# Streamed weights in a ring of slots: two neighbouring units as one transfer of 2 MB

## The chip, the cores and the metric

The kernel runs on all 8 cores of one Trainium2 chip. Each core works on its own 32 of the 256 tokens and reads every weight for itself from its own copy in memory, so the cores exchange nothing. The metric is the device time in microseconds of the slowest core.

## What is computed

One layer of a streaming encoder on x of 256 x 2048 in float32. Cut to what matters:

```python
h = layer_norm(x, ln_in_g, ln_in_b)
z = h @ w_in                       # u_ssm, c_q, c_kv, k_r, g_attn, g_ssm
q = rms_norm(c_q) @ w_uq           # 16 heads, 128 + 64 (rope) each
kv = rms_norm(c_kv) @ w_ukv
attn = chunk_causal_attention(q, k, v)          # chunks of 64 tokens
y = gelu(s5_ssm(u_ssm, ...)); ssm = y * sigmoid(y @ w_glu)
merged = sigmoid(g_attn) * (attn @ w_proj_attn) + sigmoid(g_ssm) * (ssm @ w_proj_ssm)
h = layer_norm(ALPHA * h + merged @ w_out, ln_mix_g, ln_mix_b)
# PEER: 8 heads, top 16 of 128 + 128 product keys, so 128 experts for each token
expert, gate = product_key_top16(h @ w_pq, sub_keys)
y = sum_k gate * gelu(h . u_tab[expert]) * v_tab[expert]
out = layer_norm(ALPHA * h + y, ln_ffn_g, ln_ffn_b)
```

Two kinds of bytes make up the traffic of a core: the weight matrices, each read once, and the rows of `u_tab` and `v_tab` (8 KB each) that its 32 tokens choose, gathered by index: 32 x 128 rows from each of the two tables, 64 gathers of 128 rows.

## The kernel before

**The stream.** All weights are cut on the host into units of 128 x 2048 floats, 1 MB, laid out one after the other in the tensor `stream` in the order of use; the key-rope weights are a unit of half the size, `kr`. A plan in words (`PLAN`, turned into `STEPS` by `schedule()`) gives the order of units and of the small steps between them on TensorE; `UNITS` lists the 123 units. SP issues one transfer for each unit, in that order, each with 128 rows of 8 KB (L425 to L434).

**The ring.** A unit lands in a slot of 8 KB in each partition. There are `RING = 8` slots (`ring`), and `MORE = 6` further ones (`extra`) from unit `MORE_FROM = 50` on, when the tables of the state-space part (`powers`) are no longer needed. From `MORE_UNTIL` = 111, the first unit of the second peer block, new units take only the eight `ring` slots, and the other six go to the gathers first. `homes()` gives for each unit its slot (`HOME`), the unit that was in it before (`UNIT_BEFORE`), and the order in which the gathers take over the slots (`GATHER_HOME`, `LAST_UNIT`). It always takes a fresh slot, else the one used longest ago.

**What a transfer waits for.** On SP, before the issue of unit `u`:

```python
if UNIT_BEFORE[u] is not None:
    sp.wait_ge(s_used, UNIT_BEFORE[u] + 1)
elif HOME[u] == SLOTS - 1:
    sp.wait_ge(s_bu, EIGHTS)
elif HOME[u] >= RING:
    sp.wait_ge(s_carry, SC)
```

`s_used` counts the units that TensorE has used up. The extra slots wait for `s_carry` (the state-space carries are made) and the last of them for `s_bu`, the four `bu` steps, whose operand lies there. TensorE waits before each unit for the landing semaphore of its slot (`landed(u)`), which counts 16 for each transfer into that slot.

**What TensorE does with a unit.** For most stages it is four matmuls of 32 x 512 outputs (L1149; in the value stage L1143); for the `ssm` and `kv` stages eight of 128 x 512 (L1161, L1171). Between units stand the small steps: transposes, `bu` (L1274), scores, probabilities, the layer-norm gains (L1360), whose tables of 18 KB come by ScalarE's queue.

**The end of the stream.** The peer weights are four blocks of four units (units 107 to 122), each block two of the eight heads. After a block VectorE finds the top 16 of its keys, and GpSimd then issues gathers of the chosen rows, 128 rows each (L699), in an order in which u and v rows of the four blocks alternate. A gather of u rows is used by VectorE (L1075), one of v rows by TensorE (L1422). Two layer-norm steps and the output transfer (L436) end the program.

Of the kernel before, what the change touches and what calls it, by code (L numbers as in the profile page):

```python
# [32 lines left out]
P = 128  # L33
# [19 lines left out]
SW = 2048  # L53
# [9 lines left out]
RING = 8  # L63
# [107 lines left out]
MORE_UNTIL = UNIT[("peer", 1, 0)]  # L171


def homes():

    last, slots, before = [None] * SLOTS, [], []
    for u in range(NUNIT):
        fresh = [n for n in range(SLOTS) if last[n] is None and (n < RING or MORE_FROM <= u < MORE_UNTIL)]
        used = sorted((last[n], n) for n in range(RING if not MORE_FROM <= u < MORE_UNTIL else SLOTS)
                      if last[n] is not None)  # L180
        n = fresh[0] if fresh else used[0][1]
        slots.append(n)
        before.append(last[n])
        last[n] = u
    order = sorted(range(RING, SLOTS)) + sorted(range(RING), key=lambda n: last[n])
    return slots, before, order, last


HOME, UNIT_BEFORE, GATHER_HOME, LAST_UNIT = homes()
NTH_AT = [HOME[:u + 1].count(HOME[u]) for u in range(NUNIT)]  # L190

EARLY = {"valid": TT, "ln_in": 2 * KC, "dskip": SC, "quarter": 4}
UNITS_OF = {"ident": P, "fours": P, "twos": ROPE}
# [9 lines left out]
def build(nc, a, out):  # L203
    with ExitStack() as ctx:
# [3 lines left out]
        def at(name, kib, shape, dt=F32, more=0):  # L208
            return nc.alloc_sbuf_tensor_at(name, shape, dt, offset=BASE + int(kib * 1024) + more)
# [2 lines left out]
        acc, small, kvb, bub = bank[0:2], bank[2:4], bank[4:6], bank[6:8]  # L212


        ring = [at(f"ring{i}", 8 * i, [P, SW]) for i in range(RING)]
        xs = at("xs", 152, [P, STILES, 2, TO])
        x = at("x", 64, [P, TT, D])
        qr_rows = at("qr_rows", 64, [2 * TO, HEADS // 2 * ROPE])
# [9 lines left out]
        powers = at("powers", 96, [P, STILES, 2, P])  # L228
        u = at("u", 128, [P, TT, SSM])
        bbT = at("bbT", 136, [P, 2 * SC, P])  # L230
        extra = [at(f"extra{i}", 96 + 8 * i, [P, SW]) for i in range(MORE)]
        c_blk = at("c_blk", 144, [P, STILES, 2, 32])
        keysT = at("keysT", 144, [P, 2 * PH, NKEY])
        bb_rows = at("bb_rows", 152, [P, 2, SC, P])
# [149 lines left out]
        def part_of(block):  # L384
            return part[PART[block] % 2]

        slots = [*ring, *extra]

        def unit_slot(u):
            return slots[HOME[u]]  # L390

        def landed(u):
            return s_land[HOME[u]], 16 * NTH_AT[u]

        def slot(g):
            return slots[GATHER_HOME[g % SLOTS]]
# [16 lines left out]
        @block.sync  # L413
        def _(sp):
            for t in range(TT):
                sp.dma_start(x[:, t, :], a["x"][t]).then_inc(s_x[t], 16)
            sp.dma_start(early[:], a["early"]).then_inc(s_const, 16)
            sp.dma_start(ring[0][:], a["stream"][0]).then_inc(s_land[0], 16)
            sp.dma_start(bc_in[:], a["ssm_bc"]).then_inc(s_bc, 16)
            n = 0  # L420
            for u, (stage, b, p) in enumerate(UNITS):
                if UNIT_BEFORE[u] is not None:
                    sp.wait_ge(s_used, UNIT_BEFORE[u] + 1)
                elif HOME[u] == SLOTS - 1:
                    sp.wait_ge(s_bu, EIGHTS)  # L425
                elif HOME[u] >= RING:
                    sp.wait_ge(s_carry, SC)
                if u == 0:
                    n += 1
                elif stage == "kr":  # L430
                    sp.dma_start(unit_slot(u)[:, 0:KC * ROPE], a["kr"]).then_inc(s_land[HOME[u]], 16)
                else:
                    sp.dma_start(unit_slot(u)[:], a["stream"][n]).then_inc(s_land[HOME[u]], 16)
                    n += 1  # L434
            sp.wait_ge(s_rows, 2)
            sp.dma_start(out, res[:]).then_inc(s_outd, 16)  # L436
            sp.wait_ge(s_outd, 16)
# [1007 lines left out]
def stream(w):  # L1445

    w_in, w_uq, w_ukv = w["w_in"][0], w["w_uq"][0], w["w_ukv"][0]
    o_q = SSM
    o_kv, o_kr = o_q + LAT, o_q + 2 * LAT
    o_ga = o_kr + ROPE  # L1450
    o_gs = o_ga + D
    uq = w_uq.reshape(LAT, HEADS, NOPE + ROPE)
    ukv = w_ukv.reshape(LAT, HEADS, 2 * NOPE)
    stages = {
        "ssm": row_blocks(w_in[:, :SSM]), "q_lat": row_blocks(w_in[:, o_q:o_kv]),
        "kv": row_blocks(w_in[:, o_kv:o_kr]), "gate_a": turned(w_in[:, o_ga:o_gs], 4).reshape(-1, P, SW),
        "gate_s": turned(w_in[:, o_gs:], 4).reshape(-1, P, SW),
        "q_rope": halves(uq[:, :, NOPE:].reshape(LAT, HEADS // 2, 2, ROPE).transpose(0, 2, 1, 3).reshape(LAT, -1)),
        "q_nope": turned(uq[:, :, :NOPE].reshape(LAT, -1), 4).reshape(-1, P, SW),
        "q_abs": ukv[:, :, :NOPE].transpose(2, 1, 0).reshape(P, HG, SW).transpose(1, 0, 2),  # L1460
        "value": turned(ukv[:, :, NOPE:].reshape(LAT, -1), 4).reshape(-1, P, SW),
        "proj_a": turned(w["w_proj_attn"][0], 4).reshape(-1, P, SW), "glu": halves(turned(w["w_glu"][0], 2)),
        "proj_s": turned(w["w_proj_ssm"][0], 4).reshape(-1, P, SW), "out": w["w_out"][0].reshape(-1, P, SW),
        "peer": row_blocks(w["w_peer_q"][0]),
    }
    units = []
    for stage, b, p in UNITS:
        if stage != "kr":
            per = ROWS[stage][1] if stage in ROWS else 4
            units.append(stages[stage][b * per + p])  # L1470
    kr = w_in[:, o_kr:o_ga].reshape(KC, P, ROPE).transpose(1, 0, 2).reshape(P, KC * ROPE)
    return np.stack(units), kr


def context(core):
# [74 lines left out]
```

## Time and profile before

| | us |
|---|---|
| three runs | 612.93, 613.95, 612.50 |
| their median | 612.93 |
| the profiled execution | 611.94 |
| its span (slowest core, core 4) | 610.1 |
| spans of the eight cores | 605.9 to 610.1 |

The span runs from a core's first to its last instruction; the execution's own time is 1.8 us longer, as some time lies before and behind it. The page gives for each engine its busy time, for the DMA engines their busy share and GB/s in 40 slices, and for each queue its packets, bytes and share of the time of the 16 DMA engines. q1 is the queue of SP (the stream), q10 that of ScalarE (small tables, keys), q0 that of GpSimd (gathers); q8 and q14 fetch instructions.

### The profile page before, as it was taken

What the parts mean: (1) busy time and instruction counts of PE and PEld (TensorE: products, weight loads), DVE (VectorE), ACT (ScalarE), POOL (GpSimd) and SP (SyncE); (2) the same over time, 40 slices, a digit from 0 to 9 for tenths busy, and PEclk for the clock granted to TensorE, in tenths of its full rate; (3) what the DMA queues carried; (4) which work ended last, traced back from release to release, by engine and by line L of the source; (5) the groups of instructions that cost most, each with busy time, mean ns of one, the idle gap of its engine ahead of it and who ended that gap; (6) DMA issues with size and microseconds to landing.
All of it is one profiled execution on the core that took longest, in us unless ns stands there. A gap on an engine that the chain in (4) does not pass through costs nothing.

```text
span 610.1 us, 5643 instructions; the slowest of 8 cores (605.9 to 610.1 us)
## 1 busy us (share of the span) xinstructions
PE 387.4 (63%) x2152; PEld 150.6 (25%) x2152; DVE 217.8 (36%) x560; ACT 80.2 (13%) x152; POOL 205.5 (34%) x247
## 2 busy tenths in 40 slices
PE   0899689989899879786666558643106205303663
PEld 0543234346544335362110013222000000000000
DVE  6931000039795010100000022776997370173002
ACT  3601213000311343210010012101000000000000
POOL 2399898600055200000000000313536583485310
PEclk9999889999799979797965657765555655655556
DMA  8999999999999999999999999999999999999992
GB/s 253 327 345 342 341 327 335 341 338 344 338 337 316 346 341 347 344 334 330 341 338 347 345 326 335 334 343 338 343 332 340 336 338 342 344 327 341 342 322 80
DMA packets 28172, 200.72 MB, mean 329 GB/s; under 512 B 3401, under 2 KB 3529, under 8 KB 3826
## 3 DMA queue, kind: packets, MB, share of 16 engines
q1 hardware_dynamic: 18432, 131.89, 64.1%
q0 software_dynamic: 9216, 67.11, 32.3%
q10 hardware_dynamic: 498, 1.37, 0.7%
q8 instruction: 17, 0.28, 0.2%
q14 instruction: 9, 0.07, 0.0%
HBM read 200.10 MB, written 0.26 MB: 328 GB/s over the span
## 4 chain that ended last, share of the span: by engine, by line
PE 36%; DMA 29%; POOL 11%; DVE 10%; issue 10%; ACT 4%; DVEq 0%; POOLq 0%; ACTq 0%
DMA ring<-in_stream 11%; DMA extra<-in_stream 10%; PE bank L1161 9%; PE bank L1149 9%; POOL ring L699 7%; PE bank L1171 5%; DVE junk L1075 4%; POOL extra L699 4%; DMA extra<-in_experts_v,idx 3%; DMA ring<-in_experts_v,idx 2%; PE bank L1336 2%; PE bank L1251 2%; PE bank L1143 1%; PE bank L1320 1%; DMA prm<-in_ssm_prm 1%
## 5 line engine op out<-in xcount | busy, mean ns | idle before, releaser
L699 POOL DMA_INDIRECT extra<-in_experts_u,idx x18 | 30.0, 1669 | 201.3 <-DVEq L1064 177.0
L1422 PE MATMUL bank<-ring,wd 128*32 128x512 f32 x160 | 35.2, 971 | 50.8 <-DMA ring<-in_experts_v,idx 50.8
L1149 PE MATMUL bank<-ring,hT 128*32 128x512 f32 x376 | 56.0, 692 | 14.3 <-DMA ring<-in_stream 13.7
L1422 PE MATMUL bank<-extra,wd 128*32 128x512 f32 x96 | 23.2, 1060 | 64.1 <-DMA extra<-in_experts_v,idx 64.1
L1161 PE MATMUL bank<-ring,hT 128*128 128x512 f32 x128 | 58.3, 610 | 2.3 <-DMA ring<-in_stream 2.3
L1075 DVE SCALAR_TENSOR_TENSOR junk<-ring,h_rep 128x2048 f32<-128x2048 f32 x14 | 32.1, 2292 | 40.4 <-DMA ring<-in_experts_u,idx 39.4
L699 POOL DMA_INDIRECT ring<-in_experts_v,idx x20 | 36.1, 1807 | 25.4 <-issue 23.5
L1075 DVE SCALAR_TENSOR_TENSOR junk<-extra,h_rep 128x2048 f32<-128x2048 f32 x18 | 41.3, 2294 | 9.2 <-DMA extra<-in_experts_u,idx 8.5
L820 DVE TENSOR_TENSOR ssm_m<-bank,bb_rows 128x512 f32<-128x512 f32 x16 | 10.3, 684 | 67.3 <-PE bank L1251 67.2
L1161 PEld LDWEIGHTS bank<-ring,hT 128*128 128x128 f32 x128 | 24.3, 194 | 34.3 <-issue 33.1
L699 POOL DMA_INDIRECT ring<-in_experts_u,idx x14 | 15.1, 1082 | 30.5 <-issue 25.7
L680 POOL TENSOR_TENSOR xs<-z_own,turns 128x512 f32<-128x512 f32 x4 | 5.1, 1269 | 59.9 <-DVE z_own L877 59.9
L1422 PEld LDWEIGHTS bank<-ring,wd 128*32 128x32 f32 x160 | 3.9, 135 | 82.5 <-DMA ring<-in_experts_v,idx 54.8
L1422 PEld LDWEIGHTS bank<-extra,wd 128*32 128x32 f32 x96 | 2.5, 139 | 84.4 <-issue 31.3
L1149 PE MATMUL bank<-ring,mixT 128*32 128x512 f32 x72 | 16.4, 1004 | 10.4 <-DMA ring<-in_stream 9.7
L699 POOL DMA_INDIRECT extra<-in_experts_v,idx x12 | 15.5, 1288 | 21.0 <-issue 18.6
L1149 PEld LDWEIGHTS bank<-ring,hT 128*32 128x32 f32 x376 | 10.6, 117 | 37.9 <-issue 24.8
L1149 PE MATMUL bank<-extra,mixT 128*32 128x512 f32 x56 | 12.7, 996 | 9.2 <-DMA extra<-in_stream 9.2
L974 DVE SCALAR_TENSOR_TENSOR res<-res,bank 128x512 f32<-128x512 f32 x1 | 0.7, 689 | 49.9 <-PE bank L1149 49.9
L605 ACT ACTIVATE wgt<-dot 128x8 f32<-128x8 f32 x4 | 0.8, 208 | 130.1 <-DVE junk L1075 130.1
L883 DVE BATCH_NORM_STATS2 stats<-bank 128x6 f32<-128x512 f32 x1 | 0.7, 700 | 47.6 <-PE bank L1422 47.6
L620 POOL TENSOR_TENSOR tab_m<-powers,lam_pw 128x16 f32<-128x16 f32 (+6 forms) x14 | 10.2, 728 | 21.7 <-DVEq L760 20.5
(311 smaller groups left out, 629.9 us busy)
## 6 DMA issues: line engine op xcount, KB each, us to landing
ring<-in_stream SPq DMA_DIRECT2D x93, 1024.0 KB, 23.2
extra<-in_stream SPq DMA_DIRECT2D x29, 1024.0 KB, 30.8
x<-in_x SPq DMA_DIRECT2D x2, 1024.0 KB, 8.0
bc_in<-in_ssm_bc SPq DMA_DIRECT2D x1, 1024.0 KB, 15.2
keysT<-in_keysT ACTq DMA_DIRECT2D x1, 1024.0 KB, 11.0
ring<-in_kr SPq DMA_DIRECT2D x1, 512.0 KB, 21.3
ring<-in_experts_v,idx POOLq DMA_INDIRECT x20, 15.1
extra<-in_experts_u,idx POOLq DMA_INDIRECT x18, 15.0
```

The source lines that it names most:

```text
L620: pool.tensor_tensor(m0, c, pc, ALU.mult)
L699: pool.indirect_dma_start(out=slot(g)[:], out_offset=None, in_=a["experts_" + w], in_offset=at_).then_inc(s_gath[g % SLOTS], 16)
L820: last = dve.tensor_tensor(m[c], v, b, ALU.mult)
L1075: dve.scalar_tensor_tensor(junk[:], slot(g)[:], 1.0, h_rep[:], ALU.mult, ALU.mult, accum_out=dot[:, b, i // 4, i % 4:i % 4 + 1]).then_inc( ...
L1143: last = pe.matmul(o[:, v], olT[:, p, TO * h:TO * (h + 1)], w[:, 512 * j + P * n:512 * j + P * (n + 1)], start=p == n == 0, stop=p == part ...
L1149: last = pe.matmul(o, source[stage](k), w[:, 512 * j:512 * (j + 1)], start=p == 0, stop=p == parts - 1)
L1161: last = pe.matmul(o[t][:], hT[:, 4 * p + j, t * P:(t + 1) * P], w[:, 512 * j:512 * (j + 1)], start=p == 0 and j == 0, stop=p == 3 and j == 3)
L1171: last = pe.matmul(kvb[t][:], hT[:, 4 * p + j, t * P:(t + 1) * P], w[:, 512 * j:512 * (j + 1)], start=p == 0 and j == 0, stop=p == 3 and j ...
L1251: last = pe.matmul(o[:, 64 * n:64 * (n + 1)].rearrange("p (a h) -> p a h", a=TT), powers[:, s, n % 2, :], u[:, :, 32 * s:32 * (s + 1)], st ...
L1320: pe.matmul(o, qaT[:, c, w], ckvT[:, c, :], start=c == 0, stop=False)
L1336: last = pe.matmul(o[:], ckv[:, t, c * P:(c + 1) * P], probsT[:, t, :], start=t == 0, stop=t == TT - 1)
L1422: last = pe.matmul(acc[0][TO * c:TO * (c + 1), :], wd[b % 2][:, i, :], slot(g)[:, 512 * c:512 * (c + 1)], start=False, stop=n == PAIRS * P ...
```

## The change

From unit 50 on (`MORE_FROM`), two neighbouring units become one transfer, unless one of them is `kr` (unit 56). `transfers()` lists the transfers: units 0 to 49 alone, then (50, 51), (52, 53), (54, 55), `kr` alone, and (57, 58) to (121, 122): 36 pairs. On the host a pair's units are put side by side, so that a partition's row is 16 KB, in a tensor `pairs` of its own. The 14 slots lie at the same addresses as before but are allocated as seven double slots (`pair`), and a pair takes both halves of one. `homes()` now works by transfers: a pair takes the fresh or longest unused double slot and waits for the later of the two units that were there. A pair lands on the semaphore of its first half's slot, and TensorE waits on it before both units. The extra slots open as before: the first two double ones wait for `s_carry`, the third, now with units 54 and 55, for `s_bu`. Behind `kr`, which takes one half of a double slot, the other half stays empty for a round. Matmuls and the steps between them are the same and in the same order.

```diff
+def transfers():
+
+    of, u = [], 0
+    while u < NUNIT:
+        two = u >= MORE_FROM and u + 1 < NUNIT and "kr" not in (UNITS[u][0], UNITS[u + 1][0])
+        of.append((u, u + 1) if two else (u,))
+        u += len(of[-1])
+    return of
...
 def homes():
 
-    last, slots, before = [None] * SLOTS, [], []
-    for u in range(NUNIT):
-        fresh = [n for n in range(SLOTS) if last[n] is None and (n < RING or MORE_FROM <= u < MORE_UNTIL)]
-        used = sorted((last[n], n) for n in range(RING if not MORE_FROM <= u < MORE_UNTIL else SLOTS)
-                      if last[n] is not None)
-        n = fresh[0] if fresh else used[0][1]
-        slots.append(n)
-        before.append(last[n])
-        last[n] = u
+    last, slots, before = [None] * SLOTS, [None] * NUNIT, {}
+    for units in TRANSFERS:
+        u, n = units[0], len(units)
+        more = MORE_FROM <= u < MORE_UNTIL
+        places = [range(k, k + n) for k in range(0, SLOTS if more else RING, n)]
+        fresh = [p for p in places if last[p[0]] is None]
+        p = fresh[0] if fresh else min(places, key=lambda p: max(last[k] for k in p))
+        before[u] = None if fresh else max(last[k] for k in p)
+        for k, unit in zip(p, units):
+            slots[unit] = k
+            last[k] = unit
...
-        ring = [at(f"ring{i}", 8 * i, [P, SW]) for i in range(RING)]
+        pair = [at(f"pair{i}", 16 * i if i < RING // 2 else 32 + 16 * i, [P, 2 * SW]) for i in range(SLOTS // 2)]
+        slots = [pair[i // 2][:, SW * (i % 2):SW * (i % 2 + 1)] for i in range(SLOTS)]
+        ring = slots[0:RING]
...
         def landed(u):
-            return s_land[HOME[u]], 16 * NTH_AT[u]
+            return s_land[HOME[FIRST[u]]], 16 * NTH_AT[u]
...
-            n = 0
-            for u, (stage, b, p) in enumerate(UNITS):
+            n, pairs = 1, 0
+            for u, *rest in TRANSFERS[1:]:
                 if UNIT_BEFORE[u] is not None:
                     sp.wait_ge(s_used, UNIT_BEFORE[u] + 1)
-                elif HOME[u] == SLOTS - 1:
+                elif HOME[u] + len(rest) == SLOTS - 1:
                     sp.wait_ge(s_bu, EIGHTS)
...
+                elif rest:
+                    sp.dma_start(pair[HOME[u] // 2][:], a["pairs"][pairs]).then_inc(s_land[HOME[u]], 16)
+                    pairs += 1
...
+    pairs = [np.concatenate([unit(u) for u in us], 1) for us in TRANSFERS if len(us) == 2]
```

SP's queue where the extra slots open, before (`ring` and `extra` are slots; the wait named is the semaphore):

```order
L433 DMA ring_50<-in_stream 128x2048 [waits unit_used]
L433 DMA extra_72<-in_stream 128x2048 [waits carry_made]
L433 DMA extra_73<-in_stream 128x2048 [waits carry_made]
L433 DMA extra_74<-in_stream 128x2048 [waits carry_made]
L433 DMA extra_75<-in_stream 128x2048 [waits carry_made]
L433 DMA extra_76<-in_stream 128x2048 [waits carry_made]
L433 DMA extra_77<-in_stream 128x2048 [waits bu_made]
L431 DMA ring_51<-in_kr 128x1024 [waits unit_used]
L433 DMA ring_52<-in_stream 128x2048 [waits unit_used]
```

and the same place of SP's queue with the change:

```order
L457 DMA pair_49<-in_stream 128x2048 [waits unit_used] x2
L454 DMA pair_53<-in_pairs 128x4096 [waits carry_made]
L454 DMA pair_54<-in_pairs 128x4096 [waits carry_made]
L454 DMA pair_55<-in_pairs 128x4096 [waits bu_made]
L452 DMA pair_50<-in_kr 128x1024 [waits unit_used]
L454 DMA pair_51<-in_pairs 128x4096 [waits unit_used]
L454 DMA pair_52<-in_pairs 128x4096 [waits unit_used]
```

Six transfers into the extra slots became three of twice the size. The fifth of them (unit 54), which waited for the carries, now goes with the sixth and waits for `bu`.

TensorE at the first of these units, before:

```order
L1149 MATMUL bank<-extra_72,hT 32x512 [waits unit_landed8]
L1149 MATMUL bank<-extra_72,hT 32x512 x3
L1171 MATMUL bank<-extra_73,hT 128x512 [waits unit_landed9]
L1171 MATMUL bank<-extra_73,hT 128x512 x7
L1367 MATMUL bank<-xs,c_blk 32x32 [waits states_made,small_emptied_by_scalar]
```

and with the change:

```order
L1173 MATMUL bank<-pair_53,hT 32x512 [waits unit_landed8]
L1173 MATMUL bank<-pair_53,hT 32x512 x3
L1195 MATMUL bank<-pair_53,hT 128x512 [waits unit_landed8]
L1195 MATMUL bank<-pair_53,hT 128x512 x7
L1391 MATMUL bank<-xs,c_blk 32x32 [waits states_made,small_emptied_by_scalar]
```

The order is unchanged; both units of the pair stand behind one landing.

## Rows read from the trace of the kernel before

**Rows 1.** The page: busy time by engine, DMA share and GB/s in 40 slices, packets.

```profile
span 610.1 us, 5643 instructions; the slowest of 8 cores (605.9 to 610.1 us)
...
PE 387.4 (63%) x2152; PEld 150.6 (25%) x2152; DVE 217.8 (36%) x560; ACT 80.2 (13%) x152; POOL 205.5 (34%) x247
...
DMA  8999999999999999999999999999999999999992
GB/s 253 327 345 342 341 327 335 341 338 344 338 337 316 346 341 347 344 334 330 341 338 347 345 326 335 334 343 338 343 332 340 336 338 342 344 327 341 342 322 80
DMA packets 28172, 200.72 MB, mean 329 GB/s; under 512 B 3401, under 2 KB 3529, under 8 KB 3826
```

**Rows 2.** The page, DMA queues: packets, MB, share of 16 engines' time.

```profile
q1 hardware_dynamic: 18432, 131.89, 64.1%
q0 software_dynamic: 9216, 67.11, 32.3%
q10 hardware_dynamic: 498, 1.37, 0.7%
q8 instruction: 17, 0.28, 0.2%
```

**Rows 3.** Busy time by stretch, core 4 (columns in the first row).

```profile
core 4: us, PE busy (x) PEld busy (x) DVE busy (x) ACT busy (x) POOL busy (x), PEclk, DMA share, GB/s
45.00:155.00 110.00, 99.90 (x561) 48.24 (x559) 22.33 (x35) 17.27 (x29) 66.57 (x113) 0.95 1.00 338
175.00:265.00 90.00, 80.97 (x513) 36.89 (x513) 23.56 (x70) 23.56 (x44) 16.41 (x18) 0.92 1.00 338
265.00:375.00 110.00, 72.13 (x473) 21.56 (x473) 6.56 (x15) 9.80 (x17) 0.00 (x0) 0.71 1.00 336
415.00:600.00 185.00, 62.24 (x276) 9.54 (x275) 86.42 (x127) 4.36 (x10) 89.06 (x56) 0.53 0.98 333
```

**Rows 4.** The same columns: core 0, core 3 in two stretches, and core 4.

```profile
175.00:375.00 200.00, 155.29 (x983) 59.45 (x981) 32.73 (x96) 33.12 (x60) 17.35 (x20) 0.81 1.00 340
...
415.00:600.00 185.00, 63.12 (x270) 7.75 (x269) 87.01 (x129) 3.71 (x8) 93.55 (x55) 0.52 0.96 327
...
175.00:375.00 200.00, 154.66 (x1002) 58.57 (x1000) 29.62 (x90) 34.96 (x63) 14.60 (x17) 0.80 1.00 339
...
175.00:375.00 200.00, 153.10 (x981) 58.45 (x983) 30.11 (x85) 33.37 (x61) 16.41 (x18) 0.81 1.00 337
```

**Rows 5.** GB/s of core 4 from 175 to 375 us in 40 slices of 5 us.

```profile
GB/s 323 320 342 341 282 352 349 333 346 339 342 344 351 336 357 344 328 360 339 310 311 351 321 359 338 333 342 333 331 372 346 329 359 334 346 336 344 303 322 339
```

**Rows 6.** Issues between 154:157, 171:174.6, 264.5:268, 372:381 us; last number: us to landing.

```profile
extra<-in_stream SPq DMA_DIRECT2D x5, 1024.0 KB, 27.2
...
ring<-in_stream SPq DMA_DIRECT2D x4, 1024.0 KB, 28.4
...
ring<-in_stream SPq DMA_DIRECT2D x2, 1024.0 KB, 19.9
...
ring<-in_stream SPq DMA_DIRECT2D x4, 1024.0 KB, 24.6
```

**Rows 7.** Waits of SP and of TensorE: total us, times, longest.

```profile
SPq L433 <- PE bank L1149: 175.1, 79, 15.9
SPq L433 <- PE bank L1274: 13.2, 1, 13.2
...
PE bank L1360 <- DMA gains<-in_ln_mix: 4.8, 1, 4.8
PE bank L1360 <- DMA gains<-in_ln_ffn: 1.4, 1, 1.4
```

**Rows 8.** GpSimd's timeline from 380 us, then the chain from 378 us: start, us, what.

```profile
389.17 1.16 POOL L699 DMA_INDIRECT extra<-in_experts_u,idx  x1 [177.03 <-DVEq L1064]
...
379.96 31.14 DMA ring<-in_stream
```

**Rows 9.** The timeline at the end: start, us, what.

```profile
602.18 1.08 PE L1422 MATMUL bank<-ring,wd 128*32 128x512 f32 x4
...
607.72 0.35 SPq L436 DMA_DIRECT2D out<-res  x1
```

More of the change, by code:

```diff
@@ L171 @@
 MORE_UNTIL = UNIT[("peer", 1, 0)]
-def homes():
-    last, slots, before = [None] * SLOTS, [], []
-    for u in range(NUNIT):
-        fresh = [n for n in range(SLOTS) if last[n] is None and (n < RING or MORE_FROM <= u < MORE_UNTIL)]
-        used = sorted((last[n], n) for n in range(RING if not MORE_FROM <= u < MORE_UNTIL else SLOTS)
-                      if last[n] is not None)
-        n = fresh[0] if fresh else used[0][1]
-        slots.append(n)
-        before.append(last[n])
-        last[n] = u
+def transfers():
[5 more added lines that the diff above has]
+    return of
+TRANSFERS = transfers()
+def homes():
+    last, slots, before = [None] * SLOTS, [None] * NUNIT, {}
[9 more added lines that the diff above has]
+            last[k] = unit
     order = sorted(range(RING, SLOTS)) + sorted(range(RING), key=lambda n: last[n])
@@ L189, with nth_at @@
 HOME, UNIT_BEFORE, GATHER_HOME, LAST_UNIT = homes()
-NTH_AT = [HOME[:u + 1].count(HOME[u]) for u in range(NUNIT)]
+FIRST = {u: units[0] for units in TRANSFERS for u in units}
+def nth_at(u):
+    return sum(HOME[units[0]] == HOME[FIRST[u]] and units[0] <= FIRST[u] for units in TRANSFERS)
+NTH_AT = [nth_at(u) for u in range(NUNIT)]
 EARLY = {"valid": TT, "ln_in": 2 * KC, "dskip": SC, "quarter": 4}
@@ L230, in build @@
         bbT = at("bbT", 136, [P, 2 * SC, P])
-        extra = [at(f"extra{i}", 96 + 8 * i, [P, SW]) for i in range(MORE)]
         c_blk = at("c_blk", 144, [P, STILES, 2, 32])
@@ L385, in part_of @@
             return part[PART[block] % 2]
-        slots = [*ring, *extra]
         def unit_slot(u):
@@ L427, in _ @@
                     sp.wait_ge(s_carry, SC)
-                if u == 0:
-                    n += 1
-                elif stage == "kr":
+                if UNITS[u][0] == "kr":
                     sp.dma_start(unit_slot(u)[:, 0:KC * ROPE], a["kr"]).then_inc(s_land[HOME[u]], 16)
+                elif rest:
+                    sp.dma_start(pair[HOME[u] // 2][:], a["pairs"][pairs]).then_inc(s_land[HOME[u]], 16)
+                    pairs += 1
                 else:
@@ L1465, in stream, with unit @@
     }
[L1466 to L1470, printed above, removed]
+    def unit(u):
+        stage, b, p = UNITS[u]
+        return stages[stage][b * (ROWS[stage][1] if stage in ROWS else 4) + p]
+    units = [unit(us[0]) for us in TRANSFERS if len(us) == 1 and UNITS[us[0]][0] != "kr"]
+    pairs = [np.concatenate([unit(u) for u in us], 1) for us in TRANSFERS if len(us) == 2]
     kr = w_in[:, o_kr:o_ga].reshape(KC, P, ROPE).transpose(1, 0, 2).reshape(P, KC * ROPE)
-    return np.stack(units), kr
+    return np.stack(units), np.stack(pairs), kr
 def context(core):
@@ L1497 @@
     turns = np.stack([np.cos(ang), np.sin(ang)], 1).astype(np.float32)
-    weights, kr = stream(w)
+    weights, pairs, kr = stream(w)
     bc = [w[n][0].reshape(STILES, P, 16).transpose(1, 0, 2) for n in ("ssm_b_re", "ssm_b_im")]
@@ L1503 @@
         "stream": weights,
+        "pairs": pairs,
         "kr": kr,
```

## The prediction

> **What bounds the kernel now.** I read the page first. TensorE is busy 63% of the span and every other engine less than 37%, but the row of the DMA engines shows nine tenths or more in 38 of its 40 slices, and the row of GB/s under it stays between 316 and 347 from the second slice to the last but one [rows 1]. 200.72 MB at the mean of 329 GB/s are 610.1 us, the whole span. So the time is bytes over rate, plus a short head and a tail of some 8 us behind the last gather's matmul (602.18 to the end) [rows 9]. No engine's work can matter unless it lets the transfers run dry or changes their rate.
>
> Then the queues: the stream (q1) holds 131.89 MB and 64.1% of the DMA engines' time, the expert gathers (q0) 67.11 MB and 32.3% [rows 2]. 9216 packets for the 64 gathers are 144 for each transfer of 1 MB (1,048,576 bytes): 128 of 8 KB and 16 others, one for each engine, which I take to be the completion marks.
>
> Then stretches. With the eight-slot ring core 4 gets 338 GB/s at a DMA share of 1.00, with fourteen slots 338 and 336, in the gathers 333 at 0.98 [rows 3]. The stretch 175 to 375 us is the one that the change touches; there the cores get 337 to 340 [rows 4].
>
> **What goes and what comes.** From unit 50 on, 72 units travel as 36 pairs. One unit, the key-rope weights, stays alone. The bytes are the same: 36 x 2.097 = 75.5 MB, which at 337 GB/s take 224 us. Each pair replaces 288 packets by 144, so 36 x 144 = 5184 of the 28172 packets [rows 1] go, 324 for each DMA engine.
>
> *Price of a packet.* No row gives it directly, so I compare two queues with different packet sizes [rows 2]. All shares are of 16 engines x 610.1 us = 9762 us. q1: 64.1% are 6257 us for 131.89 MB, 47.4 us per MB at 140 packets per MB. q10: 0.7% are 68 us for 1.37 MB, 49.9 us per MB at 364 packets per MB. 2.4 us for 224 packets is 11 ns per packet. As 0.7% is a rounded number (0.65 to 0.75%), the same division gives -5 to 27 ns. So 324 packets are worth 3.6 us of every DMA engine's time, with ends of -1.6 and 8.7 us.
>
> *How much of that comes back as time.* Two rows disagree. For engine time as the limit: in the gathers the DMA engines idle for 2 to 4% of the stretch and the rate falls with it (333 at 0.98, 327 at 0.96: both 340 per busy share, as in the stream), rather than the remaining packets going faster [rows 3, 4]. Against it: at a share of 1.00 and with the same 8 KB packets, slices of 5 us range from 282 to 372 GB/s [rows 5]. An engine that can move 372/16 is not held at 337/16 by what it spends per packet; something common to the engines is short, and then a packet less only makes the next one wait longer. I take half: 3.6 / 2 = **1.8 us**. The ends are 0, all of it absorbed, and 3.6, all of it returned.
>
> The Trainium skill (DMA: Bandwidth & Descriptors, "Why small descriptors are slow") has some 3 cycles of overhead per packet beside one cycle for 32 bytes. An estimate by it is 515 cycles in place of 518 for two packets of 8 KB, 0.6% of 224 us or 1.3 us, where my row gives 3.6 at most; no row here resolves the difference.
>
> *The first of a pair lands later.* TensorE now waits for both units on one semaphore, so the first comes up to one unit's time later: 1.05 MB at 338 GB/s, 3.1 us. *The slots are refilled later.* SP waits until the second unit of the pair that was in the slots has been used, again one unit later, 3.1 us, and some 1.1 us for the matmuls that now follow the landing back to back. Together 7.3 us at most come off the backlog, the time from issue to landing. That backlog is 27.2 us in the middle when the extra slots open, 19.9 us at its lowest (264.5 to 268 us) and 24.6 us at the end of the stream (372 to 381) [rows 6]. 19.9 - 7.3 leaves 12.6 us of queued transfers. The key-rope unit also takes a pair of slots alone, so for one round 13 slots serve instead of 14, another 3.1 us; that is near 172 us, where the backlog is 28.4 us [rows 6]. Cost: 0. The other end would be a dry queue, which needs another 12 us of delay.
>
> *The wait for the last two slots.* Before, unit 55 alone waited for the four `bu` results; SP stood there for 13.2 us [rows 7]. Now the pair of units 54 and 55 waits, and behind it on SP the key-rope transfer and the next pairs, as before. Unit 54 thus goes out at about 171.6 us and no longer at 156. What was issued there just before lands in 27.2 us [rows 6], so the engines have work until about 182. The `bu` step stands ahead of the pairs' first use on TensorE, so no circle arises. Cost 0.
>
> *The handover to the gathers.* Each peer block's four units are two whole pairs, so the last unit of a block lands with its pair, when it landed before; the top-k work starts at most 1.1 us later. The first gather went out at 389.17 [rows 8], while the last stream transfer, issued at 379.96, took 31.14 us to land [rows 8]. So 22 us of slack cover it, and the gathers keep their own packets. Slots of gathers 0 to 5 are in both orders free long before. Cost 0.
>
> *Small transfers.* The two gain tables on ScalarE's queue share the engines with the stream; TensorE waited 4.8 and 1.4 us for them [rows 7]. Were turns taken packet by packet, turns of 16 KB could double this: 6 us later at worst, against the same backlog. Cost 0.
>
> **The sum.** Profiled execution 611.94 us (span 610.1) - 1.8 = 610.1 us. The median of the three runs before is 612.93, 1.0 above the profiled one. On it the forecast is 612.9 - 1.8 = **611.1 us**. What a measurement here can tell from no change is 0.2%, 1.2 us: 611.7 to 614.1 is "the same".
>
> **Rivals.** *Supply bound, no change.* Memory gives what it gives, and packets only queue for it. For it: the 372 GB/s slice, and eight cores within 337 to 340 in the same stretch [rows 4, 5]. Against it: the rate that falls with the gathers' idle share. The time is 612.9. If the transfers were cut back into 8 KB packets on the way, the time is the same, but then the packet count would not fall. The Trainium skill (HBM Reference, "Specifications") has the two cores of a pair share one memory's bandwidth, some 358 GB/s for each; the 340 seen here lie 5% under that.
>
> *Slower: neighbouring rows 16 KB apart.* Up to now partition rows lie 8 KB apart in memory, and one engine's successive starts with them. In a pair every start moves to a multiple of 16 KB, and the engines, which begin together, could meet more often in the same part of memory. The nearest rows are the two patterns that exist: rows 8 KB apart (338 at share 1.00) and scattered rows (333 at 0.98) [rows 3]. Per busy share they differ by under 1%, in favour of the scattered ones, and in plain GB/s by 1.5%. Taking 1.5% as the price, 224 us become 3.4 us longer: 616.3 us. It decides against the forecast from 0.8% on and makes the kernel slower by over 0.2% from 0.5% on. A far row on the same side is q8: 17 packets of 16 KB in 0.2% of the engines' time are 1.15 us each, three times an 8 KB packet of the stream (47.4 us per MB, 0.39 us) [rows 2]; those are instruction fetches with another target, so I don't scale from them. The Trainium skill (DMA: Bandwidth & Descriptors, "Latency and other measured facts") reports that copies with row distances of large powers of two, 512 KiB and more, lose up to half their rate; a distance of 16 KB is far below what it lists.
>
> *Slower: the queue runs dry.* If late pairs, the late slots and the gain tables add up beyond 19.9 us, each further us of dry queue is one us of time. Two gaps of 2 us would be 617 us. Against it is the 12.6 us left over.
>
> **Chances.** Forecast, 1.8 us faster with 0 to 3.6 around it: 0.43. Supply bound: 0.32. Rows 16 KB apart: 0.19. Dry queue: 0.06. So faster by over 0.2% 0.43, within 0.2% 0.32, slower 0.25. The range reaches down to 612.9 - 3.6 = 609.3 and, for the packet price's upper end, a little further to 608.0. Upwards it ends at 616.3, the price of the slower rival. The forecast's own range is 609.3 to 612.9.
>
> **What the profile would show.** About 5184 packets fewer (28172 - 5184 = 22988), 36 issues of 2048 KB, and the same 200.72 MB. If the forecast holds, the stretch 175 to 375 us shows 339 to 342 GB/s on most cores and the peer stage ends 1 to 3 us earlier, with the gathers' rate unchanged. Supply bound: the same 337 to 340 with half the packets. Rows 16 KB apart: 335 or less at a share of 1.00 in that stretch alone. Dry queue: a DMA share under 0.99 near 180, 265 or 375 us. I am wrong in a larger way if the gathers' stretch changes, since nothing in my sum touches it.

## The result and the profile after

The changed kernel takes 615.69 us, the median of 7 runs (614.4 to 617.15), against 613.02 us (611.63 to 613.95) for 7 runs of the kernel before. The ratio is 1.0041 with a 95% interval of 1.0027 to 1.0056: **slower by 0.4%, 2.7 us**. The forecast was 611.1 us. 615.7 lies inside the range, but on the other side of zero. In some executions of any of these kernels the cores of one die run at a lower granted clock and take some per cent longer; all ratios below leave such executions out.

The page of the changed kernel (the profiled execution took 614.4 us, core 5 is the slowest):

```profile
span 612.6 us, 5607 instructions; the slowest of 8 cores (610.1 to 612.6 us)
...
PE 407.8 (67%) x2152; PEld 162.5 (27%) x2152; DVE 217.7 (36%) x560; ACT 80.1 (13%) x152; POOL 204.9 (33%) x247
...
DMA  8999999999999999998999999999999999999993
GB/s 243 324 345 303 319 344 337 350 312 344 344 328 336 336 344 341 337 337 274 321 343 341 341 348 344 347 337 332 326 344 342 344 336 341 334 340 332 340 345 126
DMA packets 22988, 200.72 MB, mean 328 GB/s; under 512 B 2825, under 2 KB 2953, under 8 KB 3250
...
q1 hardware_dynamic: 13248, 131.89, 63.8%
q0 software_dynamic: 9216, 67.11, 32.1%
...
pair<-in_pairs SPq DMA_DIRECT2D x36, 2048.0 KB, 20.4
pair<-in_stream SPq DMA_DIRECT2D x50, 1024.0 KB, 15.1
```

The change did what it says: 22988 packets (28172 - 5184), 36 issues of 2048 KB, the same 200.72 MB. Two other things stand out against [rows 1]. TensorE is busy for 20 us more with the same 2152 matmuls. And the row of GB/s has two dents, slices 4 and 5 (46 to 77 us, 303 and 319) and slice 19 (276 to 291 us, 274).

The first dent by stretch: core 1 after, then core 1 before, 45 to 70 us (columns as in [rows 3]).

```profile
45.00:70.00 25.00, 25.00 (x93) 9.63 (x91) 2.11 (x3) 1.72 (x3) 23.17 (x34) 0.81 0.85 279
```

```profile
45.00:70.00 25.00, 23.58 (x138) 8.96 (x136) 2.11 (x3) 4.56 (x8) 23.16 (x35) 1.00 0.99 341
```

No pair exists yet at this point; the ring has eight slots and both kernels give TensorE the same work. The granted clock is 0.81, between the 1.2 and the 2.4 GHz level, where it was 1.00 (2.4 GHz) before. TensorE is busy for all 25.00 us, so here it is the bound: the slots come free late, and the DMA engines stand idle. All eight cores show the 0.81 (shares from 0.85 to 0.99). The Trainium skill (TensorE: Matmul & The Clock Gate, "Part 1") tells of a third level of 13/16 of full speed, to which a limit on peak current takes all cores of a die at once; 13/16 is 0.8125, and this row agrees with it. By the page the load brings this level; here the same work on the same eight cores ran at 1.00 in the trace before, so the load alone did not decide it.

The second dent, 275 to 290 us: cores 0, 1 and 5 after, and then core 4 before.

```profile
275.00:290.00 15.00, 13.49 (x205) 10.31 (x207) 0.69 (x1) 1.19 (x2) 0.00 (x0) 1.00 0.78 247
...
275.00:290.00 15.00, 11.93 (x168) 7.81 (x163) 0.69 (x1) 1.79 (x3) 0.00 (x0) 1.00 1.00 363
...
275.00:290.00 15.00, 13.46 (x192) 10.32 (x196) 0.69 (x1) 1.19 (x2) 0.00 (x0) 1.00 0.79 267
```

```profile
275.00:290.00 15.00, 10.15 (x86) 3.28 (x82) 0.69 (x1) 1.20 (x2) 0.00 (x0) 0.79 0.99 328
```

This one is in the pairs' stretch. The matmul counts point to the reason: core 5 runs 192 matmuls there where core 4 ran 86 before. TensorE is still at work that it had finished by then in the earlier trace. How late it is shows at the last `bu` results, in TensorE's timeline before and after (start, us, what):

```profile
170.46 1.13 PE L1274 MATMUL bank<-u_blk,bbT 128*128 128x128 f32 x8 [0.28 <-DVE ssm_m L869]
```

```profile
179.90 2.32 PE L1298 MATMUL bank<-u_blk,bbT 128*128 128x128 f32 x16
```

They end at 171.6 and at 182.2 us: 10.6 us later (core 4 before, core 5 after; the mean over the eight cores is 11.6 us). What that does to the backlog is told by core 5 after. A pair issued at 258.9 us takes 21.4 us to land, so until 280.3, and the next one is issued at 277.49. Its issues from 258 to 260 us, its SP timeline, and SP's waits:

```profile
pair<-in_pairs SPq DMA_DIRECT2D x1, 2048.0 KB, 21.4
```

```profile
277.49 0.33 SPq L454 DMA_DIRECT2D pair<-in_pairs  x1
```

```profile
SPq L454 <- PE bank L1173: 155.7, 27, 31.1
SPq L454 <- PE bank L1167: 21.6, 2, 18.2
SPq L454 <- PE bank L1298: 17.4, 1, 17.4
```

2.8 us of transfers were queued when the next came. I call this the backlog: the time from an issue to the landing of the transfer that was issued just before it. In the trace before, core 4 issued at 258.36 a transfer that took 23.0 us (until 281.4), and the next at 265.12: 16.3 us were queued. By the same working, with issues left out where the trace lacks the landing before them, the lowest backlog of each core between 240 and 300 us was 13.9 to 18.6 us before (mean 16.5) and is -1.0 to 5.1 us now (mean 2.7; below zero is a dry queue, and core 5 with its 2.8 us already has a share of 0.79).

**Account of this profile.** GB/s by time for each stretch, mean over the eight cores: from 45 to 70 us each core moves 7.61 MB where it moved 8.55, so it falls 0.94 MB or 2.8 us behind. From 265 to 290 us it is 7.91 MB for 8.41, 0.50 MB or 1.5 us. In 185 to 265 us (338.8 for 339.4 GB/s), 290 to 375 (339.1 for 340.4) and 415 to 590 (337.6 for 337.8) the rates are the same within 0.4%, and from 70 to 155 us the differences cancel (342.0 for 335.8 up to 115 us, 334.2 for 341.9 behind it). The two dents are 4.3 us; the mean span of the eight cores is 3.7 us longer (611.7 for 608.0), the slowest core's 2.5 us. **Two thirds of the dents lie where the change has not begun**, with a clock that the trace before did not have. So the question for the experiments was what the change itself costs, at either pace of TensorE.

### The profile page after: what moved, and what is told of

It reads as the page before. It is cut to its first block, busy times and chain, and to the rows that moved or that the text cites. A ratio compares the mean times of both kernels' runs of the same rounds, so it can differ in the third digit from the quotient of the medians.

```text
span 612.6 us, 5607 instructions; the slowest of 8 cores (610.1 to 612.6 us)
## 1 busy us (share of the span) xinstructions
PE 407.8 (67%) x2152; PEld 162.5 (27%) x2152; DVE 217.7 (36%) x560; ACT 80.1 (13%) x152; POOL 204.9 (33%) x247
## 2 busy tenths in 40 slices
DMA packets 22988, 200.72 MB, mean 328 GB/s; under 512 B 2825, under 2 KB 2953, under 8 KB 3250
## 4 chain that ended last, share of the span: by engine, by line
PE 46%; DMA 17%; DVE 12%; POOL 11%; issue 10%; ACT 3%; DVEq 0%; POOLq 0%; ACTq 0%
PE bank L1173 13%; PE bank L1185 11%; POOL pair L723 11%; DMA pair<-in_pairs 7%; PE bank L1195 5%; DMA pair<-in_experts_v,idx 5%; DVE junk L1099 4%; PE bank L1275 3%; DMA pair<-in_stream 2%; PE bank L1360 2%; PE bank L1167 1%; DMA prm<-in_ssm_prm 1%; PE bank L1344 1%; DMA gains<-in_ln_ffn 1%; DMA gains<-in_ln_mix 1%
## 5 line engine op out<-in xcount | busy, mean ns | idle before, releaser
L1446 PE MATMUL bank<-pair,wd 128*32 128x512 f32 x256 | 61.9, 1060 | 107.8 <-DMA pair<-in_experts_v,idx 107.8
L723 POOL DMA_INDIRECT pair<-in_experts_u,idx x32 | 44.7, 1398 | 226.9 <-DVEq L1088 174.4
L1099 DVE SCALAR_TENSOR_TENSOR junk<-pair,h_rep 128x2048 f32<-128x2048 f32 x32 | 73.4, 2293 | 46.4 <-DMA pair<-in_experts_u,idx 44.7
L1185 PE MATMUL bank<-pair,hT 128*128 128x512 f32 x128 | 67.6, 692 | 0.5 <-DMA pair<-in_stream 0.5
L1173 PE MATMUL bank<-pair,hT 128*32 128x512 f32 x416 | 66.6, 754 | 0.2 <-ACT sig_s L511 0.2
L723 POOL DMA_INDIRECT pair<-in_experts_v,idx x32 | 51.5, 1611 | 43.4 <-issue 37.3
L1173 PE MATMUL bank<-pair,mixT 128*32 128x512 f32 x128 | 25.3, 935 | 21.3 <-DMA pair<-in_pairs 20.6
L1185 PEld LDWEIGHTS bank<-pair,hT 128*128 128x128 f32 x128 | 27.3, 218 | 38.2 <-issue 37.3
L1195 PE MATMUL bank<-pair,hT 128*128 128x512 f32 x64 | 30.1, 629 | 0.0
L1275 PEld LDWEIGHTS bank<-u,powers 128*128 128x128 f32 x128 | 17.6, 223 | 5.7 <-issue 5.7
L1275 PE MATMUL bank<-u,powers 128*128 128x64 f32 x128 | 18.3, 308 | 0.0
L1173 PE MATMUL bank<-pair,attT 128*32 128x512 f32 x128 | 17.4, 690 | 0.7 <-issue 0.7
L1195 PEld LDWEIGHTS bank<-pair,hT 128*128 128x128 f32 x64 | 12.6, 201 | 16.0 <-issue 16.0
```

Of the source, the lines that this page charges most:

```text
L723: pool.indirect_dma_start(out=slot(g)[:], out_offset=None, in_=a["experts_" + w], in_offset=at_).then_inc(s_gath[g % SLOTS], 16)
L1099: dve.scalar_tensor_tensor(junk[:], slot(g)[:], 1.0, h_rep[:], ALU.mult, ALU.mult, accum_out=dot[:, b, i // 4, i % 4:i % 4 + 1]).then_inc( ...
L1173: last = pe.matmul(o, source[stage](k), w[:, 512 * j:512 * (j + 1)], start=p == 0, stop=p == parts - 1)
L1185: last = pe.matmul(o[t][:], hT[:, 4 * p + j, t * P:(t + 1) * P], w[:, 512 * j:512 * (j + 1)], start=p == 0 and j == 0, stop=p == 3 and j == 3)
L1195: last = pe.matmul(kvb[t][:], hT[:, 4 * p + j, t * P:(t + 1) * P], w[:, 512 * j:512 * (j + 1)], start=p == 0 and j == 0, stop=p == 3 and j ...
L1275: last = pe.matmul(o[:, 64 * n:64 * (n + 1)].rearrange("p (a h) -> p a h", a=TT), powers[:, s, n % 2, :], u[:, :, 32 * s:32 * (s + 1)], st ...
```

## The experiments

My theory after the result: packets of 16 KB save something, coupling two slots takes some us off the backlog, and that costs time only when TensorE is late. Rivals: the 16 KB rows are slow; coupling costs by itself.

**1. Both kernels again, and two in between.** before_again and after_again are the kernels unchanged. split_joint keeps the paired slots and waits but moves each half by its own transfer with 8 KB packets, both on one landing semaphore:

```
elif rest:
    for half in (0, 1):
        sp.dma_start(unit_slot(u + half)[:], a["stream"][n + half]).then_inc(s_land[HOME[u]], 16)
```

split_own gives each half its own semaphore (`s_land[HOME[u + half]]`), so only the release of the slots is still joint.

> The kernel before, unchanged, on the chip of the three kernels below. It settles whether the lower granted clock of the profile after (0.70 to 0.71, against 0.74 to 0.75 before, and already in the stretch 45 to 115 us that the change does not touch) belongs to the chip or to the kernel. Theory 'chip': clock 0.70 to 0.72 here too, stream backlog near 265 us some 10 us lower than the 19.9 us of the first profile. Theory 'kernel': clock 0.74 to 0.75 and 340 GB/s from 45 to 155 us, as in the first profile. Time 613 either way.

> The changed kernel once more beside the others: 1.003 to 1.005 of before. Theory 'queue runs dry' (late pairs and late slots): a stretch of some 10 us near 180 or 275 to 290 us with a DMA share under 0.85 on several cores, and 337 to 343 GB/s wherever the share is 1.00. Theory 'rows 16 KB apart': 335 GB/s or less from 185 to 270 us at share 1.00 on all cores.

> The change without its packets: the same pairs, slots and waits, but each pair goes as two transfers of 1 MB with 8 KB packets from the old stream, both on one landing semaphore. Theory 'queue runs dry': as slow as the change, 1.003 to 1.005 of before, the same dry stretches. Theory 'rows or packets of 16 KB': back at 1.000, since both are gone.

> As split_joint, but each half lands on its own semaphore, so that TensorE starts on the first unit when it is there; only the release of slots is still by pairs. Theory 'queue runs dry' by late landings: 1.000 to 1.002. By late release: still 1.003 or more. Theory 'rows or packets of 16 KB': 1.000, the same as split_joint.

Ratios to the kernel before (609.39 us there): before_again 0.9986 [0.9945, 1.0027], after_again **0.9971** [0.9941, 1.0001] (608.44 us, where I had expected 1.003 to 1.005), split_joint 0.9988 [0.9952, 1.0023], split_own 0.9999 [0.9962, 1.0036]. The slowdown did not come back, and neither did the low clock. Core 4 of after_again:

```profile
45.00:155.00 110.00, 99.49 (x570) 48.41 (x568) 23.87 (x41) 17.78 (x31) 67.07 (x114) 0.97 1.00 341
275.00:290.00 15.00, 9.85 (x50) 2.41 (x54) 0.00 (x0) 0.60 (x1) 0.00 (x0) 0.70 1.00 343
290.00:375.00 85.00, 51.53 (x252) 12.12 (x245) 5.86 (x14) 7.41 (x13) 0.00 (x0) 0.65 1.00 344
```

At clock 0.97 there is no dent at 275 us, and the stretch with pairs runs at 343 and 344 GB/s. The coupling costs no time that can be measured here: the split kernels take the time of before. Intervals of 0.3 to 0.4% on each side are too wide to size the packets' gain.

What the coupling takes is seen in the backlog. The lowest one, as a mean over the cores, is 17.5 us in before_again (12.0 to 21.2 by core), 13.8 in after_again (10.6 to 18.7), 14.0 in split_joint and 13.2 in split_own. So 3 to 4 us go, with packets of 8 KB as with 16 KB, and they go in split_own too, where only the release of the slots is joint: the late release takes them. Each mean is from one profile, and the cores overlap.

**2. TensorE made late on purpose.** The carries' matmuls of the first six blocks run twice, some 11 us more of TensorE from 122 us on (26.2 us of these matmuls on core 6 of lag_before, 15.5 on core 2 of before_again), in the kernel before (lag_before), the changed one (lag_after), split_joint (lag_joint), and the changed one with pairs from unit 85 only (lag_late):

```
for n in 2 * [*range(8)] if k < 6 else range(8):
```

> The kernel before with TensorE held up on purpose: six of the eight carry steps do their 16 matmuls twice (same operands, same result), some 11.3 us more on TensorE between 122 and 152 us, about the lag that the lower clock gave in the profile after. Before has some 16 us of queued transfers at its lowest point near 265 us, so theory 'queue runs dry': no dry stretch there and 1.000 to 1.002 of before (a little may go dry near 145 us, where only eight slots serve). Theory 'clock itself' or 'supply': nothing to say of a difference, the same for all four kernels.

> The changed kernel with the same 11.3 us of extra matmuls. At its lowest point it has some 10 us of queued transfers, so theory 'queue runs dry': a stretch of 10 to 15 us near 280 us with a DMA share of 0.75 to 0.9 on most cores, 2 to 4 us lost, and so 1.003 to 1.006 of lag_before, where without the lag the change was 0.997 of before. Theory 'the loss came from the chip, not from the lag': still 0.997 of lag_before.

> Pairs with joint slots and landing but two transfers of 1 MB and 8 KB packets, with the same lag. Theory 'queue runs dry': the same dry stretch as lag_after and about 1 us slower than it, as the packets save nothing. Theory '16 KB packets suffer under lag': as fast as lag_before.

> Pairs only from unit 85 on, behind the stretch in which TensorE is the bound, with the same lag. Theory 'queue runs dry': no dry stretch near 280 us; 0.998 to 1.000 of lag_before and so faster than lag_after by 2 to 4 us. Theory 'late release hurts anywhere': slower than lag_before.

Ratios: lag_before 0.9974 [0.9941, 1.0007], lag_after 0.9993 [0.9956, 1.0029], lag_joint 1.0019 [0.9983, 1.0055], lag_late 1.0016 [0.9974, 1.0058]. The runs behind these ratios spread widely (lag_late from 609.8 to 616.2), so the times decide nothing; the 2 to 4 us that I expected between lag_before and lag_after are neither shown nor excluded. The traces say more: between 265 and 290 us, core 4 of lag_before and then of lag_after,

```profile
265.00:290.00 25.00, 19.99 (x230) 12.44 (x228) 0.69 (x1) 3.58 (x6) 0.00 (x0) 1.00 0.99 339
```

```profile
265.00:290.00 25.00, 20.77 (x231) 12.63 (x229) 0.69 (x1) 3.58 (x6) 0.00 (x0) 1.00 0.89 297
```

The same lateness (230 and 231 matmuls in the stretch) leaves this core's queue full with single units and dries it with pairs. Core 4 is the clearest case: cores 6 and 7 of lag_before have a share of 0.92 too, and core 7 of lag_after has 1.00. The mean share of the eight cores is 0.975 in lag_before, 0.94 in lag_after, 0.93 in lag_joint and 0.96 in lag_late, and the mean lowest backlog is 7.2, 3.2, 3.7 and 5.6 us. lag_joint has 8 KB packets, so both point to the coupling and not to the packet size. Of the two the backlog is the better witness: lag_joint's low share comes mostly from cores 2 and 3 (0.82 and 0.78), which have the lowest granted clocks of that trace. For lag_late I had expected no dry stretch near 280 us; from 275 to 290 us its mean share is 0.94.

**3. The packets by themselves.** stream8 and stream16 compute nothing: SP alone streams 377 MB through the ring on all eight cores, as 360 transfers of 1 MB (HALVES is 2) or as 180 of 2 MB (HALVES is 1), each slot taken again as soon as its last transfer has landed.

```
for i in range(ROUNDS * NPAIR):
...
    for half in range(HALVES):
...
        sp.dma_start(to, a["stream"][HALVES * (i % NPAIR) + half]).then_inc(s_land[slot], 16)
```

> The disputed price by itself: no computation, only SP streaming 120 units three times over (360 transfers of 1 MB, 8 KB packets, 377.5 MB) into the 14 slots on all 8 cores, each slot refilled once it has landed; the output is all zeros. At the 340 GB/s of the kernel's stream 1110 us and some us of head and tail. It is the base for stream16.

> The same bytes and slots in 180 transfers of 2 MB with packets of 16 KB; output all zeros. Theory 'half of the packet's price comes back' (324 packets less per engine were 1.8 us, so 1620 less are 9 us): 0.992 of stream8. Theory 'supply bound': 1.000. Theory 'all of it': 0.984. Theory 'rows 16 KB apart': 1.005 or more.

Measured: 1122.0 us (1120.53 to 1128.15, 4 runs) and 1117.07 us (1114.54 to 1119.3, 4 runs). The pages of stream8 and of stream16:

```profile
GB/s 302 341 343 336 347 345 341 343 343 342 338 343 343 336 348 342 337 346 339 339 347 342 333 348 340 340 344 340 344 340 342 343 341 337 343 342 336 344 344 206
...
q1 hardware_dynamic: 51984, 377.77, 98.5%
```

```profile
GB/s 286 331 345 344 344 341 343 344 344 344 348 345 342 343 346 346 344 345 344 348 345 343 346 345 345 346 344 342 344 348 345 344 343 344 342 348 345 342 344 159
...
q1 hardware_dynamic: 26064, 377.76, 98.3%
```

The ranges do not overlap. 4.9 us for (51984 - 26064) / 16 = 1620 packets of each DMA engine are 3.0 ns each, a ratio of 0.9956 where half of the packet's price would have given 0.992 and none of it 1.000. The change's 324 packets are then **1.0 us**. Whether the packets or the transfers bring it (180 fewer here, 36 fewer in the change) is not separated; both are one fifth of this run's, so the 1.0 us is the same. The rival of rows 16 KB apart falls: 16 KB rows are the faster ones, and the steadier (341 to 348 GB/s from the third slice on, where 8 KB rows have 333 to 348).

**4. Both kernels a third time.**

> The kernel before again, to have its granted clock from 45 to 155 us and its dry stretches on this chip. If this chip gives the low clock (0.81 there), theory 'queue runs dry' expects a share near 0.97 to 0.99 from 45 to 115 us here too, and 1.00 from 265 to 290 us; at the high clock 1.00 in both.

> The changed kernel on the same chip: at the high clock 0.996 to 0.999 of before_third; at the low clock 1.003 to 1.005, with a dry stretch (share under 0.85 for some 10 us) near 280 us on several cores.

before_third 0.9999 [0.9989, 1.0010], after_third 1.0007 [0.9993, 1.0021] (609.72 us for 609.27). Both have a mean clock of 0.96 from 45 to 155 us and a mean DMA share of 1.00 from 275 to 290. No gain and no loss can be told; 0.996 to 0.999 was expected.

**5. More lateness.** lag19_before and lag19_after run all carries' matmuls twice and those of the first two blocks three times, by my estimate 18.8 us more in all; lag19_late is lag19_after with pairs from unit 85 only. after_fourth is the change once more.

```
for n in (3 if k < 2 else 2) * [*range(8)]:
...
two = u >= 85 and u + 1 < NUNIT and "kr" not in (UNITS[u][0], UNITS[u + 1][0])
```

> The kernel before with more lag: all carry steps twice, the first two three times, 18.8 us more on TensorE between 122 and 160 us. Lowest backlog before was 16 us, so theory 'queue runs dry': now before runs dry too, for about 19 - 16 = 3 us; 1.004 to 1.008 of before.

> The change with the same 18.8 us. Lowest backlog 10 us, so about 19 - 10 = 9 us dry less 1 us for the packets: theory 'queue runs dry': 1.011 to 1.014 of before and 4 to 6 us slower than lag19_before. Rival 'the change costs nothing under lag, the first comparison was the chip': equal to lag19_before or 1 us faster.

> Pairs only from unit 85 on, 18.8 us of lag. Slots up to unit 84 are refilled one by one as before, so theory 'queue runs dry': within 1 us of lag19_before, and 4 us or more faster than lag19_after. Theory 'pairs hurt wherever they stand': as slow as lag19_after.

> The changed kernel without lag, beside them. If the granted clock from 45 to 155 us is 0.95 or more: 0.997 to 1.001 of before. If it is 0.81, as in the first comparison: 1.003 to 1.005.

lag19_before 1.0252 [1.0229, 1.0275], lag19_after 1.0307 [1.0280, 1.0335], lag19_late 1.0282 [1.0264, 1.0300], after_fourth 0.9985 [0.9970, 0.9999] (610.98 us for 611.56). For lag19_before I had expected 1.004 to 1.008. So much delay dries the queue while only single units travel, and part of the loss comes even earlier. Core 3 and then core 0 of lag19_before:

```profile
45.00:70.00 25.00, 25.00 (x101) 9.49 (x103) 2.11 (x3) 2.21 (x4) 23.17 (x33) 0.86 0.87 278
...
155.00:185.00 30.00, 27.71 (x216) 20.45 (x219) 17.70 (x52) 5.44 (x12) 0.00 (x0) 0.86 0.78 252
```

The first line is the first dent over again, in a kernel without pairs and before its added matmuls begin (at 127 us on core 0). The granted clock is 0.81 to 0.88 on the eight cores from 31 to 45 us, and the mean share from 45 to 70 us is 0.945, for 0.926 in the profile after. after_fourth, on the same chip, has 0.945 as well, and loses nothing against the kernel before there. From 155 to 185 us the mean share of lag19_before is 0.87.

Pairs cost 629.02 - 626.46 = 2.6 us on top of the delay, and the two intervals do not touch; 4 to 6 us were expected. Late pairs cost 1.6 us where under 1 was expected, and their interval overlaps both others, so their place between the two is not shown.

**6. Lateness in the right place.** The score matmuls near 240 us run three times for two head groups and twice for the other two, 15.3 us of TensorE. The 15.3 us are an estimate. This is after the ring has got its fourteen slots; nothing ahead of it changes:

```
for again in range(3 if g < 2 else 2):
    for c in range(LC):
        pe.matmul(o, qaT[:, c, w], ckvT[:, c, :], start=c == 0, stop=False)
    last = pe.matmul(o, qrT[:, w], krT[:], start=False, stop=True)
```

> The kernel before with the hold-up inside the stretch of the pairs: the score matmuls of two head groups are made three times and of the other two twice (same result), 6 groups of 2.55 us, 15.3 us more on TensorE near 240 us. Queued transfers at the lowest point without it: some 16 us. Theory 'queue runs dry': just enough, a share of 0.95 or more from 265 to 310 us and 1.000 to 1.004 of before. Rival 'any lag costs its own length': 1.02 or more.

> The change with the same 15.3 us. Queued at the lowest point without it: some 10 us, so 15.3 - 10 = 5 us dry, less 1 us for the packets and less what the neighbour core's speed gives back: theory 'queue runs dry by later release': share 0.85 or less over 25 us near 280 us, and 2 to 5 us slower than score_before. Rival 'pairs cost no backlog that matters': within 1 us of score_before.

On this chip the kernel before takes 618.5 us. score_before takes 622.41 us, 1.0049 [1.0034, 1.0064], above the 1.004 that I had as its upper end; score_after takes 624.63 us, 1.0098 [1.0075, 1.0121]. Pairs cost **2.2 us** more under the same delay, and the two intervals do not overlap. Core 1 of score_before and then of score_after, 265 to 290 us:

```profile
265.00:290.00 25.00, 22.13 (x192) 13.33 (x196) 0.69 (x1) 4.07 (x7) 0.00 (x0) 0.93 1.00 346
```

```profile
265.00:290.00 25.00, 19.73 (x164) 12.69 (x164) 1.41 (x2) 5.28 (x12) 0.00 (x0) 0.93 0.73 249
```

The mean share of the eight cores falls from 0.916 to 0.794 (0.95 or more was expected for score_before), and the mean lowest backlog from 3.1 us to zero. 0.122 of 25 us are 3.1 us of dry queue; less the 1.0 us of packets that makes 2.1, where 2.2 were measured. The 3.1 us are shown; that the 1.0 us came back in these runs is not. From 185 to 265 us, at a share of 1.00 in both, the rate with pairs is the lower one (333.6 for 336.5 GB/s), and from 155 to 185 us the higher one (337.0 for 332.4). So the close agreement is partly luck. Pairs and their packets were not separated under this delay.

## Why the prediction was wrong

**Bytes over rate: right.** Both dents in the profile after are stretches with idle DMA engines; where they are busy, the rate is that of before within 0.4% over the longer stretches.

**The packets: right in kind, too large.** I took 11 ns per packet from two queues and halved what it gave, 1.8 us. Experiment 3 gives 3.0 ns and 1.0 us. The 11 ns rested on the rounded share of a queue of 498 packets; its own ends were -5 and 27. The Trainium skill's overhead per packet (DMA: Bandwidth & Descriptors, "Why small descriptors are slow") had come to 1.3 us as an estimate; the 1.0 us of the runs is nearer to that than to mine, and no run measured it in the kernel itself.

**The failed step: "19.9 - 7.3 leaves 12.6 us of queued transfers", "Cost: 0".** The size of the backlog was wrong in two ways. The 19.9 us ran from issue to landing and so held the transfer just being issued, 3.1 us; queued were 16.3. And they came from one core of one profile with TensorE at a granted clock of 0.95 [rows 3]; core 0 of the same profile was down to 13.9. I asked what the change takes off the backlog, and never how far the backlog moves by itself. What the change takes was within my bound of 7.3 us: the mean lowest backlog is 16.5, 17.5 and 17.8 us in the three profiles of the kernel before and 13.8 and 13.9 in after_again and after_third, some 3.4 us less, and no core of these two ran dry. That is near my 3.1 + 1.1 us for the late release alone; the late landing, my other 3.1 us, does not show in the queue, as split_own, which has none, loses no less of it than split_joint. With TensorE 10.6 us late as well, 16.3 - 3.4 - 10.6 leaves 2.3 us; core 5 has 2.8. That it comes so close is luck, as the sum joins core 4 before with core 5 after: by the means it is 16.5 - 3.4 - 11.6 = 1.5 us, and the trace has 2.7, with two of the cores below zero. "Another 12 us of delay" was a fair threshold, written down and not pursued. The dry-queue rival got 0.06, and I priced it by gain tables and late pairs, not by a late TensorE.

**Not in the prediction at all: the first dent.** 2.8 of the 4.3 us come from TensorE at 0.81 with the eight-slot ring, before any pair. The prediction took the clock and the rate of [rows 3] over unchanged for the stretch ahead of unit 50, without a word.

**The wait for the last two slots, and the handover: cost 0, as predicted.** SP waited 17.4 us for `bu` for 13.2 before [rows 7], and from 155 to 185 us the mean share is 0.99, at the usual clock of after_again and after_third 1.00. The gathers' rate is unchanged (337.6 for 337.8 GB/s), though the first went out 9.8 us later than in [rows 8]. For the gain tables TensorE waited 6.2 and 2.5 us, for 4.8 and 1.4 before [rows 7].

**Rows 16 KB apart: refuted** by stream16. **Supply bound:** not settled. 1.0 us came back where I had estimated 3.6 us of packet time; either a packet costs less than the 11 ns or the supply took up the rest.

**What the change does by itself.** With TensorE at its usual pace, or a little late as in after_fourth (mean lowest backlog 9.2 us), three repeats gave 0.9971, 1.0007 and 0.9985, a mean of 0.9988. That is 0.7 us, near the 1.0 us of the packets and within what a comparison can tell from no change (0.2%). With TensorE 15 us late near 240 us it is 2.2 us slower. Of the first comparison's 2.7 us the pairs then explain, by my estimate, the second dent less the packets, 1.5 - 1.0 = 0.5 us, and only because TensorE was late; the larger part is TensorE at the low clock in code that the change leaves as it was.

**Open.** Why the clock stayed at 0.81 in that comparison and not in the later ones. All 7 runs of the changed kernel there have a mean granted clock of 0.70 to 0.71 over the span, and the three later profiles of the same kernel 0.74 to 0.75; of these only after_fourth has such spells (0.81 to 0.87 from 31 to 45 us). The clock of the kernel before in that comparison was not recorded, beyond its first profile with 0.95 from 45 to 155 us, and its times there (611.6 to 613.9 us) are like those of its first three runs. So it is not settled whether the 0.4% is the change's. Three things speak for the chip and the hour and against the change. The low clock begins ahead of the first pair. lag19_before shows the dent at 45 us without pairs. And in one run of before_again (614.2 us) cores 6 and 7 have a mean clock of 0.70 and spans of 612.4 and 609.5 us, where the other six have 604.9 to 607.7: the kernel before meets this clock too, and is longer by it. No run has the kernel before at 0.81 on all eight cores up to 155 us. No version was found that clearly beats both kernels; pairs from unit 85 without added delay were not tried.

## What to carry to other kernels

A coarser transfer spends backlog before it costs time. Count the transfers queued ahead of the next issue at the lowest point, on the worst core and without the one being issued, and set against it the change's delay **and** the lateness of the engine that frees the slots in its slowest profile. Here joining 1 MB transfers into 2 MB was worth 0.4% of pure streaming time, so it pays only where the ring has slots to spare. And where an unchanged stretch differs between two profiles, take that difference out before explaining the rest.

## What the hardware showed

- A granted clock of 0.81 held on all eight cores from 45 to 155 us, with TensorE busy for 107.2 to 108.8 of these 110 us; the trace before has 0.94 to 0.97 there, with TensorE busy for 99.3 to 101.1 us.
- When one core's queue ran dry its neighbour sped up in two pairs of cores: 247 GB/s on core 0 and 363 on core 1 in the same 15 us, for 342 and 337 before, so that core 1 picked up 26 of the 95 GB/s that core 0 left; and 267 on core 5 with 348 on core 4, for 334 and 328. Beside cores 2 and 6, which fell to 291 and 281, cores 3 and 7 stayed as before (345 for 343, 341 for 343). The first two agree with the Trainium skill (HBM Reference, "Specifications"), which has two cores share the bandwidth of one memory.
- Chips differ by more than this change: the kernel before had medians from 609.3 to 618.5 us in the five later comparisons.
